# A two-layer trunk: where the next expert block's token transposes stand

## The diff under test

On TensorE the next block's token transposes move from between the two gate-and-up halves to behind the second half, ahead of the last block's down products. ScalarE and VectorE get their halves of the token split at the matching place: behind the split of slot 0 and the activation, ahead of the split of slot 1. On GpSimd the first three gathers of a layer take their row numbers straight from the table, without a copy each. The first block's order on TensorE is as it was.

```diff
@@ pool_moe: gather
-            if isinstance(b, int) and b == 0:
+            if isinstance(b, int) and b < 3:
                 pool.indirect_dma_start(
-                    out=m["xg"][0], out_offset=None, in_=xn_d[:, :],
-                    in_offset=bass.IndirectOffsetOnAxis(ap=m["tok_i"][:, 0:1].bitcast(U32), axis=0),
-                ).then_inc(gathered[L][0], 16)
-                return count(pool, ((idx_done, idle_done), 1))
+                    out=m["xg"][which], out_offset=None, in_=xn_d[:, :],
+                    in_offset=bass.IndirectOffsetOnAxis(ap=m["tok_i"][:, b:b + 1].bitcast(U32), axis=0),
+                ).then_inc(gathered[L][which], 16)
+                return
...
         for b in range(3):
             gather(b, (b, 0))
+        count(pool, ((idx_done, idle_done), 3))
@@ act_moe: body
-                xT_hi_(b + 1, 1 - par)
                 with act.If(is_fresh(mask, b + 1)):
                     hi_block(act, L, 0, b + 1, later(place, 1))
                     middle()
+                    xT_hi_(b + 1, 1 - par)
                     hi_block(act, L, 1, b + 1, later(place, 1))
                 with act.Else():
                     count(act, (hi_done[0:1], 1))
                     middle()
+                    xT_hi_(b + 1, 1 - par)
                     count(act, (hi_done[1:2], 1))
@@ dve_moe: body
-                xT_lo_(b + 1, 1 - par)
                 with dve.If(is_fresh(mask, b + 1)):
                     lo_block(dve, L, 0, b + 1, later(place, 1))
                     middle()
+                    xT_lo_(b + 1, 1 - par)
                     lo_block(dve, L, 1, b + 1, later(place, 1))
                 with dve.Else():
                     count(dve, (lo_done[0:1], 1))
                     middle()
+                    xT_lo_(b + 1, 1 - par)
                     count(dve, (lo_done[1:2], 1))
@@ pe_moe: body
             gate_up(b, par, 0)
             if not first:
                 aT(b - 1)
+            gate_up(b, par, 1)
             if first:
-                gate_up(b, par, 1)
                 weigh_slots()
             if not last:
                 xT(b + 1, 1 - par, later(place, 1))
-            if not first:
-                gate_up(b, par, 1)
             if not first:
                 down(b - 1)
```

More of the change, by code:

```diff
@@ L772, in gather @@
             rows = bass.IndirectOffsetOnAxis(ap=now.bitcast(U32), axis=0)
[L773 to L778, removed]
+            pool.indirect_dma_start(out=m["xg"][which], out_offset=None, in_=xn_d[:, :], in_offset=rows,
+                                    bounds_check=S - 1, oob_is_err=False).then_inc(gathered[L][which], 16)
         def scatter(b, par):
```

## The computation

```python
def hierarchical_moe(xn, wg, bg, we, be, w_gate, w_up, w_down):
    # top-1 group of 4, then top-2 of its 4 experts -> gates (tokens x 16 experts)
    ...
    hg = jnp.einsum('nd,edf->nef', t, w_gate)      # n=1024, d=1024, e=16, f=256
    hu = jnp.einsum('nd,edf->nef', t, w_up)
    h = jax.nn.silu(hg) * hu * gates[:, :, None].astype(hu.dtype)
    y = h.reshape(N, N_EXPERTS * D_EXPERT) @ w_down.reshape(N_EXPERTS * D_EXPERT, D)
    return y.reshape(B, S, D)

def reference(...):
    h = x
    for layer in range(2):
        if layer == 1:
            k, v, F = shared_kv(h, kv_norm, w_k, w_v, w_f, b_f)
        hn = rmsnorm(h, mix_norm[layer])
        h = h + (pool_mixer(...) if layer == 0 else forgetting_attention(...))
        hn = rmsnorm(h, ffn_norm[layer])
        h = h + hierarchical_moe(hn, ...)
    return rmsnorm(h, final_norm)
```

## Where the time went without the edit

| what | before |
|---|---|
| median of 3 runs | 1356.6 us (1356.02 to 1358.36) |
| the profiled execution: its own time, its span | 1362.71 us, 1360.9 us |
| TensorE matmul busy over the span | 1223.5 us (90%) |
| VectorE, ScalarE, GpSimd busy | 760.3, 675.0, 330.8 us |
| stretch 100 to 150 us: TensorE busy, granted clock | 32.22 of 50 us, 0.78 |
| stretch 150 to 200 us | 50.00 of 50 us, 1.00 |
| stretch 1200 to 1250 us | 49.30 of 50 us, 1.00 |
| same stretch: VectorE, ScalarE busy | 33.38, 34.10 us |

### Profiler output for the unedited kernel

The page is one execution under the profiler, slowest core; times in us unless marked ns, Lnnn a source line. Parts: engine busy times, 40 slices in busy tenths (PEclk is TensorE's granted clock), DMA queues, the critical chain, the costliest instruction groups (busy, mean ns, idle before and its releaser), DMA issues.

```text
span 1360.9 us, 24507 instructions
## 1 busy us (share of the span) xinstructions
PE 1223.5 (90%) x7554; PEld 1066.1 (78%) x7554; DVE 760.3 (56%) x1095; ACT 675.0 (50%) x1071; POOL 330.8 (24%) x477
## 2 busy tenths in 40 slices
PE   7975999999689999999989999998999589999980
PEld 7974887878587987878778888888999578878870
DVE  6546776658363323231368878885413568675662
ACT  4332675657462322121367777774203237666663
POOL 4002365445321110000001001000001035455452
PEclk9987999999899999999989999998999699999995
DMA  8425999898561535454764544531504179999868
GB/s 300 179 99 203 326 334 312 244 310 264 142 223 52 179 93 154 126 154 135 187 182 134 142 127 125 141 110 63 188 2 172 76 290 305 322 333 292 255 186 280
DMA packets 101065, 263.33 MB, mean 193 GB/s; under 512 B 17475, under 2 KB 37579, under 8 KB 100944
## 3 DMA queue, kind: packets, MB, share of 16 engines
q1 hardware_dynamic: 84128, 211.06, 45.8%
q0 software_dynamic: 16672, 50.37, 15.3%
q10 hardware_dynamic: 144, 0.52, 0.1%
HBM read 262.40 MB, written 71.83 MB: 246 GB/s over the span
## 4 chain that ended last, share of the span: by engine, by line
PE 76%; issue 6%; DVE 5%; DMA 5%; ACT 4%; SPq 2%; POOL 0%; DVEq 0%; POOLq 0%; ACTq 0%
PE ps L421 18%; PE ps L423 17%; PE ps L422 17%; PE ps L1611 6%; PE ps L1879 4%; PE ps L1866 2%; PE ps L1895 2%; PE ps L1896 2%; PE ps L1867 2%; PE ps L1627 2%; PE ps L1755 1%; PE ps L1904 1%; DMA h<-h_d 1%; DMA h_d<-y,idx_to 1%; DVE w_lo L398 1%
## 5 line engine op out<-in xcount | busy, mean ns | idle before, releaser
L398 DVE TENSOR_TENSOR w_lo<-raw,w_hi 128x2048 fp32r<-128x2048 f32 x67 | 152.9, 2289 | 53.3 <-ACT w_hi L395 50.8
L421 PE MATMUL ps<-w_hi,xT_hi 128*128 128x512 f32 x368 | 152.1, 413 | 12.3 <-DVE w_lo L398 7.4
L423 PE MATMUL ps<-w_hi,xT_lo 128*128 128x512 f32 x368 | 146.0, 397 | 0.0
L422 PE MATMUL ps<-w_lo,xT_hi 128*128 128x512 f32 x368 | 144.6, 393 | 0.0
L395 ACT ACTIVATE w_hi<-raw 128x2048 fp32r<-128x2048 f32 x63 | 120.4, 1913 | 28.3 <-PE ps L423 26.8
L885 POOL TENSOR_TENSOR o_tok<-o_pair 128x256 f32<-128x256 f32 x32 | 23.6, 737 | 419.0 <-DVE o_pair L1536 419.0
L1521 DVE TENSOR_REDUCE neg_max<-ps 128x1 f32<-128x1024 f32 (+7 forms) x128 | 96.5, 755 | 37.1 <-PE ps L1868 24.7
L1117 ACT ACTIVATE group_hi<-ps 128x512 fp32r<-128x512 f32 (+2 forms) x192 | 87.6, 491 | 59.6 <-PE ps L1879 55.2
L1529 DVE TENSOR_TENSOR group_lo<-ps,group_hi 128x512 fp32r<-128x512 f32 (+2 forms) x192 | 100.3, 550 | 16.0 <-ACT group_hi L1117 14.4
L421 PE MATMUL ps<-hT_hi,w_hi 128*128 128x512 f32 x256 | 100.3, 392 | 2.1 <-issue 2.1
L423 PE MATMUL ps<-hT_hi,w_lo 128*128 128x512 f32 x256 | 99.7, 389 | 0.0
(11 more groups left out here) (268 smaller groups left out, 3325.1 us busy)
## 6 DMA issues: line engine op xcount, KB each, us to landing
raw<-in_w_gate SPq DMA_DIRECT2D x72, 512.0 KB
raw<-in_w_up SPq DMA_DIRECT2D x72, 512.0 KB
raw<-in_w_down SPq DMA_DIRECT2D x72, 512.0 KB
raw_third<-in_w_gate SPq DMA_DIRECT2D x32, 512.0 KB
raw_third<-in_w_up SPq DMA_DIRECT2D x32, 512.0 KB
raw_third<-in_w_down SPq DMA_DIRECT2D x32, 512.0 KB
h<-h_d SPq DMA_DIRECT2D x24, 512.0 KB, 4.4
xn_d<-xn SPq DMA_DIRECT2D x16, 512.0 KB, 2.7
```

The lines of the kernel that those rows point to most:

```text
L398: dve.tensor_tensor(w_lo[:, s, :], src, w_hi[:, s, :].bitcast(F32), ALU.subtract).then_inc(lo_done[s], 1)
L421: pe.matmul(o, a_hi, b_hi, start=first, stop=False)
L422: pe.matmul(o, a_hi, b_lo, start=False, stop=False)
L423: return pe.matmul(o, a_lo, b_hi, start=False, stop=last)
```

## A guess before measuring

TensorE was taken to set the pace in the expert blocks (busy 49.30 of 50 us), so only its waits at stage starts could be won. 1356.6 - 3.7 + 3.5 + 2 gave about 1358 us, range 1351 to 1365.

## Measured

Change in run time: +0.91%.

| | before | changed |
|---|---|---|
| median of 4 runs | 1356.71 us (1356.02 to 1358.36) | 1370.49 us (1368.14 to 1375.37) |
| ratio, 95% interval | 1 | 1.0091 (1.0067 to 1.0116) |
| span of the profiled execution | 1360.9 us | 1368.9 us |
| TensorE matmul busy over the span | 1223.5 us | 1220.4 us |
| layer 1, first token transposes to the end | 1094.15 to 1360.9: 266.8 us | 1088.36 to 1368.9: 280.5 us |

The change costs 13.8 us. TensorE's busy time doesn't grow (1220.4 against 1223.5 us): it waits longer. The last line of the table says where. Layer 1's expert stage and what follows it took 13.8 us more (266.75 and 280.54 us unrounded), as much as the whole loss; up to the start of that stage the changed kernel's profiled execution was even 5.8 us ahead (most of that lies outside the expert blocks, where nothing changed and single executions differ).

What follows compares the result with a forecast made beforehand.

Steps and rivals of the forecast that it cites:

- one more passage from transposes to products per block: TensorE, steady blocks: first product after transposes takes 0.31 us to the next start, not 0.23; 0.08 x 44 blocks, 3.5 us cost.
- Block 1 of layer 0: Start of layer 0's expert stage: weight split ahead of token copy lets block 1 begin near 131.1 us, gaining about 3.7 us.
- The token chain behind 12 down products: Steady blocks: 2.5 us chain must fit behind 2.7 us; stalls of 0.2 to 0.4 us at successive new-weight blocks, about 2 us.

## Review

### Why the prediction was wrong

Forecast were 1358 us and at most 1365; measured were 1370.5, 13.8 us over the kernel before.

**The main cause, which the forecast has no term for.** The change writes ScalarE's token copy into both arms of a branch. That takes ScalarE's loop over six blocks in layer 1 from 353 to 377 instructions and moves it, and at each of its three turns ScalarE then waits 4.2 to 5.3 us for instructions, 13.8 us in all, where the kernel before waited for none. Shown both ways: with the order of work untouched and ScalarE's loop only moved by 75 instructions, the kernel before took 1368.3 us instead of 1358.1, with the same three waits (13.7 us); with the changed order kept and ScalarE's loop shortened and placed well, the changed kernel took 1358.0 us against 1358.2 for the kernel before, and 1356.8 for the kernel before with its loop treated the same way. The step that failed is the list of costs. The forecast set two against the gain, one more passage from transposes to products per block (3.5 us) and stalls on the token chain (2 us), and put everything else at nothing: it moved the instructions in time alone, and not in the program, so it had no term for ScalarE's loop turn. The trace of before had the clue. In layer 0 two copies on ScalarE waited 4.94 and 3.76 us for "issue", 58 us or six blocks apart, and in layer 1 none did: a loop turn that costs depending on where it lies.

How 13.8 us of ScalarE's waiting become the loss on TensorE: at the three turns TensorE waited 1.46 + 2.27, 1.46 + 2.29 and 1.08 + 2.27 us, 10.8 together. Behind the first turn the granted clock fell as well; windows of 12 products each, up to the activation's transposes, undisturbed and behind the wait (us of the stretch, busy of the engines, then PEclk):

```profile
1181.34:1184.17 2.83, 2.83 (x13) 2.31 (x13) 0.68 (x1) 2.63 (x2) 0.00 (x0) 1.00 1.02 220
1194.94:1199.34 4.40, 4.40 (x13) 3.52 (x14) 2.15 (x1) 0.61 (x1) 3.38 (x4) 0.62 0.52 209
```

A mean of 0.62, so mostly the lower of the two levels (1.2 GHz), cost 4.40 - 2.83 = 1.6 us. One block before the first turn had to wait 1.69 us for its tokens' low part, behind a weight load that was 1.8 us late for ScalarE and held up the splits after it. 10.8 + 1.6 + 1.7 = 14.1 us, less 0.7 that the kernel before waited, is 13.4 of the 13.8 us by which the stage grew.

**Block 1 of layer 0: right in kind, a little too large.** Forecast was a gain of 3.7 us, because the weight split no longer stands behind the token copy; measured 3.2 us. The token chain took 3.1 us from the end of the transposes and not 2.5, since ScalarE ran the first block's `silu` (127.71 us) ahead of the token copy (127.99). The gain doesn't show in the total. Layer 0's loop turns cost TensorE 7.4 us after (2.33 + 1.22 + 1.48 + 2.35) and 4.7 before (2.05 + 1.10 + 1.54), which gives 2.7 of the 3.2 back.

**One more passage from transposes to products per block, 3.5 us: wrong, it costs nothing that shows.** The first product behind transposes does take 0.31 to 0.32 us to the next start, at both places now (1178.50 to 1178.82, 1184.32 to 1184.63). But the activation's two transposes took 0.23 us to the next start while the token transposes followed them, and take 0.15 us ahead of products (1184.17 to 1184.32). Five blocks of layer 1, from the fourth transposes to the ninth, took 47.8 us before (1121.92 to 1169.76) and 47.6 after (1118.80 to 1166.35). The term was read from one edge, not from the length of a block.

**The token chain behind 12 down products, about 2 us of stalls: about right.** In a steady block of layer 1 it was done at 1181.14 us, 0.2 us ahead of need. With ScalarE's loops shortened and well placed, so that no turn waits for code, the changed order waited 4.8 us behind block 1 for tokens' low parts (1.2, 1.7 and 0.5 in layer 0, 1.5 in layer 1; the profile puts the 1.7 down to "issue", but the low part was done at 318.13 us and the product began at 318.23), where the old order, treated the same, waited 2.3 us for weights' low parts (0.6, 1.3, 0.4): 2.6 us more. Block 1 of layer 0 gained 2.7 us between these two (from the first transposes of the layer 16.6 us in the old order, 13.9 in the changed one). The two cancel, as the times say: 1358.0 against 1356.8 us, equal within the intervals. Where ScalarE did stand still for 4 us, this order had less to hide it behind: the three turns of layer 1 cost TensorE 10.8 us in the changed order and 8.8 us in the old one with its loop moved.

### What to carry to other kernels

A change to a loop is also a change to where each engine's instructions lie. When an engine runs a loop with branches, look for waits put down to "issue" that return once per turn, on every engine and in every copy of the loop, and count the loop's instructions before and after an edit: code written into both arms of a branch counts twice though it runs once. To tell an order from its place, move the old order's code with harmless instructions in an idle stretch; if the loss follows the place, shorten or shift the loop and time the order again before judging it.

### What the runs showed of the hardware

With its loop badly placed ScalarE waited 3.8 to 5.5 us at a loop turn. The DMA engines' busy share during these waits was 0.94 to 1.05 in layer 1 and at the first turn of layer 0, and 0.49 to 0.68 at its second turn. At the third turn of layer 0, where the share was 0.00 during the wait, ScalarE waited 1.3 us in the changed kernel and 1.7 us in the kernel before with layer 1's loop moved, and not at all in the profile of the kernel before. That the DMA load makes the difference was not tested.

The Trainium skill, page Runtime: NRT & Kernel Launch, section Instruction fetch mechanics, says that a taken branch to code outside the two blocks at hand forces a fetch before the engine goes on. The traces agree that code is fetched at the turn: four more 8 KB packets of the instruction queue per turn, and the wait. It also says that a block has 16 KiB, 256 instructions. There the runs differ. No offset of 256-instruction pages separates ScalarE's 16 loops (two in each of eight kernels that differ in the order, the length and the place of the loop) into those that waited and those that didn't, while 128-instruction pages, three of them at hand, do; moves by 75 and 185 instructions brought the waits to a loop that a move by 128 left free. Three pages of 128 is an inference from these loops, all of 290 to 377 instructions on ScalarE, with the start of the first page fitted, and not a reading of the hardware.

VectorE's loop in layer 1 grew as well (266 to 284 instructions as the built program counts them) and showed no such wait in any run.
